# Two-block transformer on one core: earlier rows, inputs by quarters, a divided scan, a moved gated product, norms spread out, and another order for a block inverse

## The chip, the cores and the metric

The kernel runs on one core of one Trainium2 chip, in one launch. The metric is the device time in microseconds (us), the median of several runs. Lower is better.

## The reference, cut to what matters

The input is one sequence of 1024 tokens of width 1024, with 16 meta tokens in front in the first block. All numbers are fp32.

First block: `h = rms_norm(x)`, `proj = h @ w_in` gives two sets of queries and keys (4 heads of 64), values (4 heads of 128) and the state-space input `u` (512 wide). Attention is the difference of two causal softmaxes, `probs(q1,k1) - lam * probs(q2,k2)`, and is normed per head. The state-space branch (32 groups of 16 channels, 64 complex states each) is

```
x_t = ab * x_(t-1) + bb u_t        (complex, per state)
y   = c_re x_re - c_im x_im + d u
y   = gelu(y);  y = y * sigmoid(y @ w_glu + b_glu);  y = rms_norm(y)
```

Both halves go through `w_out`, then come a residual with a post-norm and a gated feed-forward network of width 2816. The second block projects to 4 retention heads and 8 RWKV-7 heads of width 64 (the delta-rule recurrence over time), then again `w_o`, a feed-forward network of width 2816, a gated per-layer embedding and a final norm.

## The kernel before

Matmuls of activations with weights are three-pass: each operand is split into a high and a low part, and hi*hi, hi*lo and lo*hi are added. GpSimd (POOL) splits each weight unit (128x1024) as it lands: `split_to` issues one operation of L530 and one of L532 for a unit. There are 6 slots for units (`SLOTS`); SyncE loads the next unit when `unit_done` says that the unit six places earlier has been used. The order of units is `ORDER`.

All engines walk the same written-out list of steps. Each part of the work is a Python generator in each engine's program, and lists of events say whose next step is issued: `PROJ_EVENTS` for the near half of the projections together with the state-space tables, `HEAD_EVENTS` for the attention of the first 512 tokens (`attention(0)`, 69 steps, four to a unit of one head and 128 queries) mixed with the far half of the projections (`project_far`, 85 pieces) and the state-space steps, and `EVENTS` for three phases. Phase 1 is `heads_half(1)` with `first_dense(0)`, phase 2 `mixing(0)` with `first_dense(1)`, phase 3 `mixing(1)` with `dense_half(0)`; `dense_half(1)` comes last, alone. In a phase the list `FILLS` says how many steps of the dense side (one is 6 matmuls of 512 columns) follow each step of the other side. An engine executes its list strictly in order.

Opening. ScalarE (ACT) issues five loads of constants, six of state-space vectors, computes `lambda_value`, and only then issues the norm's gain and the first three rows of `first_norm`. POOL, PE and VectorE (DVE) wait for the five constants.

State-space work in the head stage. The input `u` of each of four column tiles goes from PSUM to `u_t` and to `u_scratch` in HBM. When all four are there, ACT issues 8 loads that bring the whole back turned as `u_in`, then the first `gt` (factors), which lies where `u_t` lay. Eight steps `states` make `xs` from `gt` and `u_in`. DVE alone scans `xs` over 130 positions, as 10 runs of 13: `run_powers`, `scan_within` (12 steps of 4 operations over 128x320), `scan_ends` (9 of 4 over 128x32), `scan_spread` (4 parts of 8 over 128x432), in 11 steps, one after each attention step from the 27th on. Then PE makes eight output groups, and ACT stores them in `y_scratch`.

Gated product. `glu(0)` and `glu(1)` load the outputs (32 loads each), apply gelu (ACT), form the low part `yl` (DVE), multiply with `w_glu` (PE, 48 matmuls), and apply sigmoid, product, norm and a split into `act_hi` and `act_lo`. `glu(0)` is the first thing of phase 1; of the dense side 8 steps (`mix_product`, attention's half of `w_out`) go ahead of it. `attention(1)` loads its operands when `glu(0)` has ended.

Norms. `mix_norm`, `residual_half` and `dense_norm` are latency chains between ACT, DVE and PE in 6 steps (`NORM_STEPS`).

RWKV. `rwkv(h)` treats 8 units, each 128 tokens of 4 heads, in 13 steps. In each, the inverse of a 64x64 unit triangular matrix (in 16x16 blocks first) is a product of powers: `rw_level0` to `rw_level3` form X^2, X^4 and add to `inv`. `chunk_products` is a group of 8 products of 64x64 whose operands and result lie in the same half of the partitions; `rw_merge` and `rw_off_product` are groups that cross the halves.

## Time and profile before

| | |
|---|---|
| median of 3 runs | 3672.29 us (3667.94 to 3681.34) |
| the profiled execution | 3670.09 us, its span 3668.3 us |
| PE busy | 3158.4 us, 86% of the span |
| PE weight loads | 2439.6 us, 67% |
| DVE busy | 1767.3 us, 48% |
| ACT busy | 947.7 us, 26% |
| POOL busy | 1973.4 us, 54% |
| mean granted clock of PE | 0.92 |

The busy shares are averages over stages with different limits. The stages, from the start: opening to 57 us, near projections to about 208, head stage to about 590, phase 1 to about 1270, phase 2 to about 2190, phase 3 to about 3142, and the last half alone.

### The profile page before, as it was taken

The numbers are of one execution on the slowest core, as the hardware profiler recorded it, in microseconds if no ns is written. First come the engines' busy times: TensorE is split into PE (matmuls) and PEld (weight loads), VectorE is DVE, ScalarE is ACT, GpSimd is POOL, SyncE is SP. The second block draws the span as 40 slices with busy tenths as digits, with TensorE's granted clock in tenths as the row PEclk, the third lists the DMA queues.
The fourth block names the chain that finished last, engine by engine and source line by source line (L and its number), as shares of the span: only waits on it lengthen the run. The fifth ranks groups of instructions, "written<-read, shape, count | busy, mean of one in ns | idle before, by whom it ended". The sixth has DMA issues, their size and how long they took to land.

```text
span 3668.3 us, 47977 instructions
## 1 busy us (share of the span) xinstructions
PE 3158.4 (86%) x19536; PEld 2439.6 (67%) x19536; DVE 1767.3 (48%) x2367; ACT 947.7 (26%) x1665; POOL 1973.4 (54%) x1076
## 2 busy tenths in 40 slices
PE   5996496599998768988899997998899998799997
PEld 4674364476776556766677775677677776687885
DVE  6623833344443552566556554285556555422233
ACT  3111022332332232122233323313233332300012
POOL 4720222255455464755566655574666665568773
PEclk9887697799999888999999998999999999899998
DMA  4334133222222234322222223432222221322321
GB/s 139 105 98 75 33 100 116 69 68 77 75 69 66 89 118 135 122 78 75 67 76 67 82 100 124 139 108 64 80 77 75 75 87 64 121 92 92 98 93 63
DMA packets 154412, 325.76 MB, mean 89 GB/s; under 512 B 34417, under 2 KB 71473, under 8 KB 154193
## 3 DMA queue, kind: packets, MB, share of 16 engines
q1 hardware_dynamic: 58752, 213.94, 18.3%
q10 hardware_dynamic: 95440, 108.76, 9.6%
q8 instruction: 155, 2.54, 0.3%
q14 instruction: 65, 0.52, 0.0%
HBM read 279.78 MB, written 42.86 MB: 88 GB/s over the span
## 4 chain that ended last, share of the span: by engine, by line
PE 71%; DVE 18%; ACT 4%; ACTq 2%; DMA 2%; issue 2%; DVEq 0%
PE ps L1712 29%; PE ps L1741 12%; PE ps L1753 11%; PE ps L1943 2%; PE ps L1572 2%; DVE acc_dense L2130 2%; PE ps L1452 1%; DVE ffh_lo L2804 1%; DVE act_lo L2130 1%; PE ps L1482 1%; DVE local L2130 1%; PE ps L1492 1%; ACTq L898 1%; DVE added L2130 1%; DVE rq L2130 1%
## 5 line engine op out<-in xcount | busy, mean ns | idle before, releaser
L530 POOL TENSOR_TENSOR w_hi<-w_raw,ones 128x1024 fp32r<-128x1024 f32 x408 | 806.7, 1977 | 1396.3 <-DMA w_raw<-weights 1381.8
L532 POOL TENSOR_TENSOR w_lo<-w_raw,w_hi 128x1024 fp32r<-128x1024 f32 x408 | 1003.2, 2459 | 32.0
L1712 PE MATMUL ps<-act_hi,w_hi 128*128 128x512 f32 x1696 | 707.8, 417 | 6.5 <-DVE act_lo L2130 6.5
L1712 PE MATMUL ps<-act_lo,w_hi 128*128 128x512 f32 x1696 | 681.8, 402 | 0.0
L1712 PE MATMUL ps<-act_hi,w_lo 128*128 128x512 f32 x1696 | 676.6, 399 | 0.0
L1712 PEld LDWEIGHTS ps<-act_hi,w_hi 128*128 128x128 f32 x1696 | 326.6, 193 | 100.0 <-issue 17.0
L1712 PEld LDWEIGHTS ps<-act_hi,w_lo 128*128 128x128 f32 x1696 | 325.9, 192 | 75.9
L1712 PEld LDWEIGHTS ps<-act_lo,w_hi 128*128 128x128 f32 x1696 | 326.2, 192 | 67.4 <-issue 1.7
L2130 DVE TENSOR_TENSOR acc_dense<-acc_dense,ps 128x512 f32<-128x512 f32 x352 | 242.0, 688 | 243.5 <-PE ps L1741 185.2
L1741 PE MATMUL ps<-w_hi,ffh_hi 128*128 128x512 f32 x704 | 297.8, 423 | 67.1 <-DVE acc_dense L2130 65.9
L634 ACT ACT_TABLE_LOAD x204 | 261.7, 1283 | 301.7 <-PE ps L1712 100.2
L1741 PE MATMUL ps<-w_hi,ffh_lo 128*128 128x512 f32 x704 | 284.3, 404 | 0.0
L1741 PE MATMUL ps<-w_lo,ffh_hi 128*128 128x512 f32 x704 | 283.4, 403 | 0.0
L1753 PE MATMUL ps<-w_hi,act_hi 128*128 128x512 f32 x640 | 262.9, 411 | 20.9 <-DVE act_lo L2130 13.4
L1753 PE MATMUL ps<-w_hi,act_lo 128*128 128x512 f32 x640 | 257.2, 402 | 0.0
L1753 PE MATMUL ps<-w_lo,act_hi 128*128 128x512 f32 x640 | 256.8, 401 | 0.0
L2800 DVE TENSOR_TENSOR ff_f<-ff_f,ps 128x512 f32<-128x512 f32 x88 | 60.5, 687 | 315.9 <-PE ps L1712 315.0
L1741 PEld LDWEIGHTS ps<-w_hi,ffh_hi 128*128 128x128 f32 x704 | 137.7, 196 | 111.2 <-DVE acc_dense L2130 79.3
L2218 DVE TENSOR_REDUCE small<-ps 128x1 f32<-128x144 f32 (+7 forms) x64 | 49.6, 774 | 304.5 <-PE ps L1574 304.3
L1753 PEld LDWEIGHTS ps<-w_hi,act_hi 128*128 128x128 f32 x640 | 124.5, 195 | 54.0 <-DVE act_lo L2130 13.1
L1741 PEld LDWEIGHTS ps<-w_lo,ffh_hi 128*128 128x128 f32 x704 | 137.8, 196 | 31.4
L1741 PEld LDWEIGHTS ps<-w_hi,ffh_lo 128*128 128x128 f32 x704 | 138.0, 196 | 25.8
(389 smaller groups left out, 4573.2 us busy)
## 6 DMA issues: line engine op xcount, KB each, us to landing
w_raw<-weights SPq DMA_DIRECT2D x408, 512.0 KB, 3.5
rw<-rw_t ACTq DMA_DIRECT2D x24, 256.0 KB, 2.3
rw<-lora_t ACTq DMA_DIRECT2D x24, 256.0 KB, 2.0
row<-x ACTq DMA_DIRECT2D x8, 512.0 KB, 3.5
row_dense<-x ACTq DMA_DIRECT2D x8, 512.0 KB, 3.6
res<-row_dense ACTq DMA_DIRECT2D x8, 512.0 KB, 2.6
row_mix<-res ACTq DMA_DIRECT2D x8, 512.0 KB, 7.2
res<-row_mix ACTq DMA_DIRECT2D x8, 512.0 KB, 3.4
```

The source lines that it names most:

```text
L530: pool.tensor_tensor(w_hi[:, s], raw, ones[:, 0:1].to_broadcast([P, 1024]), MUL).then_inc(w_hi_made, 1)
L532: pool.tensor_tensor(w_lo[:, s], raw, w_hi[:, s].bitcast(F32), SUB).then_inc(w_ready, 1)
L634: return act.activation(out, in_, func, **kw)
L898: act.dma_start(y_raw[SG * j:SG * j + SG, m], y_view[:, :, 8 * m + j, c0:c0 + BANK // OCT]).then_inc(y_landed, 16)
L1572: mm = pe.matmul(out[:, c:c + w], q, k[:, META + c:META + c + w], start=True, stop=True)
L1712: mm = pe.matmul(out, ws[w][:, s, P * k:P * k + P], acts[a][:, k, x], start=(k, w, a) == (0, 0, 0), stop=(k, w, a) == (KT - 1, 1, 0))
L1741: mm = pe.matmul(ps[:, 2 + n % 2, :], ffh[a][:, m % 4, P * k:P * k + P], ws[w][:, s, BANK * j:BANK * j + BANK], start=(m % 2, w, a) == (0, ...
L1753: mm = pe.matmul(ps[:, kinds[2] + k, :], source[a][:, 2 * uu + kk, x], ws[w][:, pos % SLOTS, BANK * kk:BANK * kk + BANK], start=(uu, kk, w ...
L1943: mm = pe.matmul(ps[head(c), 4 + b, n * u:n * u + n], lhs[head(c), u], rhs[head(c), u], start=True, stop=True)
L2130: give(dve.tensor_tensor(out, a, b, op), signal)
L2218: give(dve.tensor_reduce(small[:, col:col + 1], score_rows(h, u, br), X_AXIS, ALU.max, negate=True), s_max)
L2800: give(dve.tensor_tensor(ff_f[:, m % 2], ff_f[:, m % 2], ps[:, 1, :], MUL), ff_prod)
```

## The change

1. The rows and the gain of the first norm are loaded before the constants, and `first_norm` comes before `lambda_value` on ACT and DVE.
2. `u_in` is loaded by quarters, each as soon as its column tile is stored. The `states` steps begin at head step 13 instead of 18. PE waits for the quarter that it needs.
3. The scan is divided by pairs of groups: DVE takes 10 of 16, POOL 6 of 16. It has 13 parts instead of 11, from head step 21, and the outputs start at step 38 and come every third step. POOL splits a weight unit between its parts.
4. `glu(0)` is issued within the head stage, at head steps 60, 63, 65 and 67, with tiles of its own and PSUM banks 2 and 3; `w_glu` for it comes in `ORDER` directly after the second half's query and key units.
5. Phase 1: the rest of `mix_product` is spread over 9 attention steps, and `mix_norm(0)` goes one step for each attention step. Phase 2: `mix_norm(1)` goes one step for each of the first six tiles of `rw_projection`, as it already is in phase 3.
6. The inverse is formed otherwise: identities are added to the powers in place, and pairs of factors are multiplied. All groups but one are `side_products`, which cross the halves of the partitions. There is one more level (`rw_level4`), and a unit has 14 steps.

```diff
-    SCAN_PARTS = 11
+    SCAN_PARTS = 13
+    VECTOR_PAIRS = 10
...
-    NORM_STEPS, RET_STEPS, RW_STEPS = HALF + 2, 4 * HALF + 1, 13 * NT + 4
+    NORM_STEPS, RET_STEPS, RW_STEPS = HALF + 2, 4 * HALF + 1, 14 * NT + 4
+    heads_starts = [[]] * (ATT_STEPS + 1) + [[U_GLU, U_GLU + 1]] + [[]] * (GLU_STEPS - 2)
...
     def fills_heads(ahead, through, rest):
-        return [ahead, 0, 0, 0] + [ahead] + spread(through - 2 * ahead, ATT_STEPS - 1) + [8, 4, 4, rest - through - 16]
+        return [ahead] + spread(8 * HALF - ahead, 9) + [1] * NORM_STEPS + spread(through - 8 * HALF - NORM_STEPS, ATT_STEPS - 10 - NORM_STEPS) + [8, 4, 4, rest - through - 16]
...
-             2: fills([10, 8, 6, 6, 4, 4], [0] * RW_TILES, len(first_starts)),
+             2: fills([8, 8, 6, 6, 4, 0], [1] * NORM_STEPS + [0] * (RW_TILES - NORM_STEPS), len(first_starts)),
...
+        states, scan, outputs = 13, 21, 38
+        at = [states + b for b in range(TB)] + [scan + n for n in range(SCAN_PARTS)] + [outputs - 1] + [outputs + 3 * b for b in range(TB)]
+        gated = (60, 63, 65, 67)
...
+    ORDER = [(0, u) for u in range(U_V, U_GLU)] + [(0, u) for u in range(U_V)] + [(1, u) for u in range(U_V, U_GLU)] + [(0, U_GLU), (0, U_GLU + 1)]
...
+        def scan_within(steps):
+            x = xs[:, :, own, 1:NOCT + 1].rearrange("p r q (i j) -> p r q i j", j=RUN)
+            now, other = [a.rearrange("p (r q i) -> p r q i", r=2, q=owned) for a in own_tmp(2 * owned * BLOCKS)]
+            for j in steps:
+                mul(now, x[:, :, :, :, j - 1], factor(0))
+                mul(other, x[:, ::-1, :, :, j - 1], factor(1))
+                mul(now, now, other, op=ADD)
+                mul(x[:, :, :, :, j], x[:, :, :, :, j], now, op=ADD)
...
+        split_to(20)
+        pool.wait_ge(ssm_x, TB)
+        pool.wait_ge(factors_ready, 2)
+        for part in range(3):
+            scan_within(range(1 + 4 * part, 5 + 4 * part))
+            split_to(21 + part)
+        scan_ends()
+        for n in range(owned // 2):
+            scan_spread(VECTOR_PAIRS + 2 * n, n == owned // 2 - 1)
+            split_to(25 + n)
...
+                    if s == 1 and m:
+                        load_inputs(m - 1)
...
+        def load_inputs(m):
+            spills_landed(m % 2)
+            act.wait_ge(ssm_landed, 16 * (6 + OCT * m))
+            for e in range(OCT):
+                act.dma_start(u_in[SG * e:SG * e + SG, 8 * m:8 * m + 8], t["u_scratch"][m, :, e, :].rearrange("(g h) c -> h g c", h=SG)).then_inc(ssm_landed, 16)
...
+                if b == 0:
+                    spills_landed(0, 1)
+                    load_input_factors(0)
...
-            act.wait_ge(ssm_scanned, 1)
+            act.wait_ge(ssm_scanned, 2)
...
+        for n in range(3):
+            load_row(0, n)
+        act.dma_start(gain_first[:, :], t["pre_mix_g"].partition_broadcast(P)).then_inc(gain_landed, 16)
         load_consts()
         load_ssm()
...
+        first_norm()
+        lambda_value()
...
+                if h == 0 and m >= 2:
+                    pe.wait_ge(glu_sig, m - 1)
...
+                        if (h, j, uu, k) == (0, 0, 0, 2):
+                            pe.wait_ge(glu_root, 1)
...
+        def side_products(lhs, rhs, at, before, after):
+            for j in range(2):
+                for side in range(2):
+                    for c in range(2):
+                        rows = head(c ^ side * before)
+                        mm = pe.matmul(ps[head(c ^ side * after), 6 + side, at + CH * j:at + CH * j + CH], lhs(rows, side, j), rhs(rows, side, j), start=True, stop=True)
+            return mm
...
         def rw_level1(v):
-            chunk_products(3, xp, xt[1])
-            chunk_products(2, xt[1], xp)
-            mark(chunk_products(1, xt[1], inv), rw_mm, nth("mm", "sq1", v))
+            pe.wait_ge(rw_act, nth("act", "x1", v))
+            side_products(of_side(zi, 1), of_side(zi, 0), 0, 1, 0)
+            mark(side_products(of_side(zi, 0), of_side(zi, 1), P, 1, 0), rw_mm, nth("mm", "sq1", v))
...
         def rw_level3(v):
-            mark(chunk_products(2, xt[1], inv), rw_mm, nth("mm", "sq3", v))
+            pe.wait_ge(rw_dve, nth("dve", "sums", v))
+            side_products(of_side(zi_next, 1), of_units(xt), 0, 0, 1)
+            for side in range(2):
+                for j in range(2):
+                    for c in range(2):
+                        at = P * (1 + side) + CH * j
+                        mm = pe.matmul(ps[head(c), 6, at:at + CH], zi[head(c), side, 0, j], inv[head(c), 2 * side + j], start=True, stop=True)
+
+        def rw_level4(v):
+            pe.wait_ge(rw_act, nth("act", "uv", v))
+            mark(side_products(lambda rows, side, j: uv[rows, 3 * side, j], lambda rows, side, j: uv[rows, 1 + side, j], 0, 1, 0), rw_mm, nth("mm", "sq4", v))
```

## Rows read from the trace of the kernel before

**Rows 1.** Busy time by stretch: us, PE, PEld, DVE, ACT, POOL busy (x), PEclk, DMA share, GB/s

```profile
0.00:57.00 57.00, 16.75 (x72) 13.48 (x72) 34.39 (x31) 26.77 (x57) 30.00 (x16) 1.00 0.47 158
...
340.00:460.00 120.00, 64.00 (x237) 43.17 (x235) 96.76 (x189) 14.46 (x46) 27.32 (x12) 0.67 0.13 40
...
590.00:630.00 40.00, 16.86 (x57) 11.94 (x58) 20.83 (x20) 17.47 (x21) 15.53 (x7) 0.75 0.29 93
...
1582.00:2190.00 608.00, 548.65 (x5335) 428.85 (x5336) 357.51 (x505) 188.39 (x298) 352.10 (x235) 0.95 0.23 71
```

**Rows 2.** Timeline of the opening: start, us, what, idle before and releaser

```profile
11.59 2.01 DVE L2130 TENSOR_TENSOR lam_parts<-lam_parts 128x128 f32<-128x128 f32 x1 [10.72 <-DMA lam_parts<-lam_vectors]
...
21.02 5.34 DVE L2137 SCALAR_TENSOR_TENSOR xn<-row,small,gain_first 16x1024 f32<-16x1024 f32 x2 [3.21 <-ACT small L634]
...
57.51 0.29 PEld L1492 LDWEIGHTS ps<-w_hi,act_hi 128*128 128x128 f32 x1 [3.16 <-DVE act_lo L2130]
```

**Rows 3.** Timeline of the head stage, ACT's queue and PE, the return of the inputs

```profile
295.80 9.04 ACTq L753 DMA_DIRECT2D u_in<-u_scratch  x8
...
317.40 2.00 PE L1540 MATMUL ps<-u_in,gt 128*64 128x130 f32 x16 [24.34 <-DMA gt<-gt_scratch]
...
453.64 0.77 PE L1555 MATMUL ps<-u_in,m_t 128*128 128x130 f32 x2 [4.49 <-DMA m_t<-kd_scratch]
```

**Rows 4.** Timeline of DVE in the scan, a step alone, two operations beside POOL, a spread

```profile
349.69 0.18 DVE L2373 COPY px<-a_step 128x16 f32<-128x16 f32 x1 [0.17 <-ACT xs L634]
...
360.06 1.44 DVE L2130 TENSOR_TENSOR local<-xs,a_step 128x320 f32<-128x320 f32 x2
361.53 0.49 DVE L2130 TENSOR_TENSOR local<-local 128x320 f32<-128x320 f32 x1
362.06 0.73 DVE L2130 TENSOR_TENSOR xs<-xs,local 128x320 f32<-128x320 f32 x1
...
364.34 2.02 DVE L2130 TENSOR_TENSOR local<-local 128x320 f32<-128x320 f32 x1
...
420.09 0.61 DVE L2130 TENSOR_TENSOR spread_tmp<-spread_tmp 128x432 f32<-128x432 f32 x1
```

**Rows 5.** Operations of POOL's line L544: duration ns min/median/max, first and last start

```profile
L544 POOL TENSOR_TENSOR fold<-id,small x32: 400/404/726, 1710.9 to 3075.4; 128x128 f32<-128x128 f32 x32
...
L544 POOL TENSOR_TENSOR sq<-kk x16: 613/615/615, 1687.7 to 3016.7; 128x256 f32<-128x256 f32 x16
...
L544 POOL TENSOR_TENSOR off<-n_t,kmask x16: 729/742/1171, 1708.8 to 3072.6; 128x256 f32<-128x256 f32 x16
```

**Rows 6.** Timeline of the near projections, DVE and POOL on tables: alone, then together

```profile
85.33 0.95 DVE L2130 TENSOR_TENSOR cab_s<-pw_s,c_t_s 128x288 f32<-128x288 f32 x2
...
104.57 1.63 POOL L544 TENSOR_TENSOR g_tmp_s<-pw_s,bb_s 128x256 f32<-128x256 f32 x2
...
104.96 1.56 DVE L2130 TENSOR_TENSOR cab_s<-pw_s,c_n_s 128x288 f32<-128x288 f32 x2
```

**Rows 7.** Timeline of the gated product, ACT's queue and PE

```profile
574.74 15.44 ACTq L898 DMA_DIRECT2D y_raw<-y_scratch  x32
...
600.31 0.79 PE L1649 MATMUL ps<-yh,w_hi 128*128 128x512 f32 x1 [12.35 <-DVE yl L2130]
...
629.51 0.80 PE L1753 MATMUL ps<-w_hi,act_hi 128*128 128x512 f32 x1 [9.13 <-DVE act_lo L2130]
```

**Rows 8.** Timeline of PE, the first and last waits around the three norms

```profile
685.38 1.94 PE L1690 MATMUL ps<-ident,xn_dense 128*128 128x128 f32 x8 [13.80 <-DVE xn_dense L2137]
...
723.19 0.80 PE L1712 MATMUL ps<-act_hi,w_hi 128*128 128x512 f32 x1 [3.71 <-DVE act_lo L2130]
...
1373.23 1.94 PE L1690 MATMUL ps<-ident,xn_dense 128*128 128x128 f32 x8 [13.96 <-DVE xn_dense L2137]
```

**Rows 9.** Chain of waits, in order of time: retention's first projections and the tiles' start in phase 3

```profile
1491.35 85.03 PE ps L1753 x366
...
2258.20 5.56 PE ps L1712 x24
...
2377.43 86.60 PE ps L1753 x366
```

**Rows 10.** Timeline of PE in an RWKV unit: groups within a half, then across the halves

```profile
1844.71 0.68 PE L1943 MATMUL ps<-xt_b,xp 64*64 64x64 f32 x16
1845.22 0.63 PE L1943 MATMUL ps<-xp,xt_b 64*64 64x64 f32 x16
1845.69 0.63 PE L1943 MATMUL ps<-inv,xt_b 64*64 64x64 f32 x16
```

**Rows 11.** Timeline of PE in the same unit, the off-diagonal products and what follows

```profile
1870.53 0.46 PE L1995 MATMUL ps<-inv,n_t 64*64 64x64 f32 x16
1870.82 0.41 PE L1995 MATMUL ps<-ident,inv 64*64 64x64 f32 x16
1871.16 0.50 PE L1712 MATMUL ps<-act_hi,w_hi 128*128 128x512 f32 x1
```

More of the change, by code:

```diff
@@ L497, in build @@
         for step, n in zip(mix, FILLS[phase]):
-            ORDER += [u if isinstance(u, tuple) else (h, u) for u in step]
+            ORDER += [(h, u) for u in step]
             EVENTS[phase].append(("mix", len(ORDER)))
@@ L585, in mixing @@
                     rw_keys(v + 1)
-                for _ in range(7):
+                for _ in range(8):
                     yield
@@ L1371, in _ @@
             pass
-        heads = attention(0)
-        far = project_far()
+        heads, far, gated = attention(0), project_far(), glu(0)
         for side in HEAD_EVENTS:
-            next({"heads": heads, "ssm": states, "far": far}[side])
+            next({"heads": heads, "ssm": states, "far": far, "glu": gated}[side])
         for _ in far:
+            pass
+        for _ in gated:
             pass
@@ L2108, in _ @@
             pass
-        heads = attention(0)
-        far = project_far()
+        heads, far, gated = attention(0), project_far(), glu(0)
         for side in HEAD_EVENTS:
-            next({"heads": heads, "ssm": states, "far": far}[side])
+            next({"heads": heads, "ssm": states, "far": far, "glu": gated}[side])
         for _ in far:
+            pass
+        for _ in gated:
             pass
@@ L2413, in scan_spread @@
                 tt(one, one, two, ADD if ri else SUB)
-                tt(out, out, one, ADD, signal if ri else dve_step)
+                if last and ri:
+                    post(dve.tensor_tensor(out, out, one, ADD), ssm_scanned)
+                else:
+                    tt(out, out, one, ADD)
         def ssm():
@@ L2429, in ssm @@
             yield
-            for part in range(4):
-                scan_within(range(1 + 3 * part, 4 + 3 * part))
+            for part in range(6):
+                scan_within(range(1 + 2 * part, 3 + 2 * part))
                 yield
@@ L2435, in ssm @@
                 yield
-            for part in range(4):
-                scan_spread(part, ssm_scanned if part == 3 else dve_step)
+            for q0, q1 in ((0, 3), (3, 6), (6, 8), (8, VECTOR_PAIRS)):
+                scan_spread(q0, q1, q1 == VECTOR_PAIRS)
                 yield
@@ L2883, in _ @@
             pass
-        heads = attention(0)
-        far = project_far()
+        heads, far, gated = attention(0), project_far(), glu(0)
         for side in HEAD_EVENTS:
-            next({"heads": heads, "ssm": states, "far": far}[side])
+            next({"heads": heads, "ssm": states, "far": far, "glu": gated}[side])
         for _ in far:
+            pass
+        for _ in gated:
             pass
```

209 lines of the change are left out of this document (123 added, 86 removed), and 6 rows, old and new, of the table STAGES.

## The prediction

> **What bounds the kernel now.** I read the busy times by stretch first, to see where PE, busy for 86% of the span, is not the bound. The opening runs with 17 us of PE work in 57 us; in the stretch 340 to 460 PE is busy for 64 us of 120 while DVE is busy for 97, and the granted clock is 0.67; the gated product holds 17 us of PE work in 40; the RWKV stretch of phase 2 has PE busy for 549 of 608 us at a clock of 0.95 [rows 1]. So time is to be had in two ways: where PE waits, by giving it other work or an earlier release, and in the RWKV stretches, where PE is nearly always at work, only by less PE work. Then I read the timeline at each waiting place for what ends the wait. The sum is made against the profiled execution, 3670.1 us with a span of 3668.3; the median of the runs is 3672.3, 2.2 above it, and I carry the difference.
>
> **The opening.** The constants release DVE at 11.6, but the first `xn` starts at 21.0, since gain and rows are issued only after `lambda_value`; PE's projections start at 57.5 [rows 2]. Thereafter the nine tiles take 36.5 us, 4.1 each, set by DVE and ACT beside POOL's splits, and that stays. Afterwards the rows are there before the constants. They now stand in front of them in ACT's queue: 64 KB, twice 512 KB and 512 KB of gain. The stretch moved 158 GB/s on the mean [rows 1]; at the queue's best (about twice that, an estimate from the share 0.47 in the same row) 1.6 MB take 5 us. So DVE starts at about 11.6 + 4 to 5 = 16, and gains 5. `lambda_value` and the exponent of the step sizes move behind the norm on DVE and ACT, 4 us of work that hides under the first value products. Bounds: 0 (the constants come 9 late) and 9 (they come at 11.6 as now). I take **5**.
>
> **Inputs by quarters.** PE waits 24.3 us for the eight loads of `u_in` (9.0 us to issue them alone) and the first `gt` [rows 3]. Three quarters now go out while column tiles are still being projected. What is late next: the first `gt` overlays `u_t`, so it waits for the last store of `u`; ACT then issues eight quarter loads (8 of about 0.5 = 4 us), copies and stores `u_t`, waits about 2 for the landing and as much for `gt`. PE has 3 us of other work there, so about 9 are left. The last quarter is issued one head step before PE needs it, 4 us to issue and 4 to land, against 4 us of cover: about 5 more. ACT's exponents queue behind these issues, and PE's scores behind them; the same 32 small pieces of time were one block of 9 before. 24 - 14 = **10**; bounds 4 (all four quarters delay the scores) and 20 (no wait is left but `gt`).
>
> **The scan.** It runs from 349.7 [rows 4] to the first output at 453.6 [rows 3], 104 us for 11 head steps. A step of `scan_within` undisturbed is 1.44 + 0.49 + 0.73 and gaps, 2.76 us; beside a split of POOL single operations go from 0.49 to 2.0 [rows 4]. DVE's own part was 7 (powers) + 33 + 8 + 20 (32 operations of 0.61) = 68 us undisturbed, some 83 as it ran. With 10 pairs of 16: 200 elements instead of 320 scale the step to about 1.9, so 7 + 23 + 8 (the ends are all fixed cost) + 13 = 51.
> POOL's part: an operation of 128 elements takes 0.40, one of 256 takes 0.61 with a broadcast or a single source and 0.74 with two full ones [rows 5]. For 120 elements 0.39 and 0.43, for 216 0.55 and 0.65, for 12 about 0.21, each with 0.08 between. Steps: 12 x 1.95 = 23, ends 9 x 1.2 = 11, spreads 3 x 5.4 = 16, together 50 us, plus six units to split at 4.4.
> Together they slow each other: two operations of DVE over 288 elements take 0.95 alone and 1.56 when POOL works on tables, which itself goes from 1.3 to 1.63 [rows 6]. That is a factor of 1.65 for DVE and 1.2 at most for POOL. While POOL works 55 us, DVE loses some 22: 51 + 22 + 10 for the splits = 83, as much as before. So the division itself brings nothing by these rows.
> The lock is the term that a page would put otherwise. The Trainium skill (SBUF — State Buffer, Who interferes with whom) says that a DVE instruction with two SBUF inputs and a GpSimd one that reads SBUF exclude each other for the whole instruction. By that rule the two parts add up, 44 + 50 + 7 and the splits, and the stretch would be about 15 us longer than by the factor above. The rows show less than full exclusion.
> What is late next: POOL. After its steps it must split the 23rd unit, whose slot is free only when the far values are done at head step 30, about 68 us into the stretch; then ends, spreads and four splits (11 + 16 + 18 and 5 for disturbance), so that `ssm_scanned` reaches 2 at about 119 and the tables land at 125. PE could be at step 38 at about 112. So PE waits about 13 there. In exchange 17 head steps lie in the stretch instead of 11. Against the old order, in which the extra five steps (3 us each) came before it and one (4 us) after: 125 - 104 - 15 - 4 = +2. I take a scan worth **-2**, bounds -22 (POOL's strided operations cost 1.5 times these rows) and +20 (DVE and POOL hardly meet).
>
> **The gated product in the head stage.** Before: from the 32 loads at 574.7 to the second part of `mix_product` at 629.5, 55 us with 14 of mix in them, so 41 [rows 7]. After: its products still take 12 to 13 us. ACT issues the loads at head step 60, 15.4 us in which no exponent is made; PE has two steps or 8 us of cover, 8 to 10 stay. At step 63 gelu, copy and `yl` stand before the products, 7.5 us as now; at 65 the squares, about 5. The end of its chain (9 us in [rows 7]) lies under attention's half of `mix_product`, but `attention(1)`'s loads, which that hid, now stand open for about 5. Sum 13 + 9 + 7.5 + 5 + 5 - 6 for the tail of attention that overlaps = 33 to 34. Gain **8**, bounds -6 (nothing overlaps) and 20. Elsewhere the edit costs nothing: its tiles and banks are its own, and its weights come two places earlier in a queue that is ahead of PE there.
>
> **The norms.** In phase 1 PE stands from 671.6 (685.4 less the wait of 13.8) to 723.2, 52 us with only 1.7 attention steps in them [rows 8]. Six attention steps now lie between the norm's steps: 4.3 more, of some 2.2 us of PE work each, **9**; bounds 0 (they are latency chains of the same two engines) and 20. In phase 2 the stretch from the end of `mix_product` (1373.2 - 14.0 = 1359.3) to retention's first product at 1491.4 is 132 us; the same work in phase 3, where the norm is already spread over the tiles, runs from 2258.2 to 2377.4, 119 us [rows 8, 9]. The difference is 13, less about 4 for the last part of `act_lo`, which four mix-norm steps no longer cover: **9**, bounds 5 and 13.
>
> **The inverse.** Groups within a half start 0.51 and 0.47 us apart [rows 10]; groups across the halves start 0.29 and 0.34 apart [rows 11]. Before: 8 groups of the first kind, 8 x 0.49 = 3.9 us a unit. After: 7 of the second and 1 of the first, 7 x 0.30 + 0.49 = 2.6. With one more switch of work, 1.2 us a unit, 16 units: 19 us, in stretches where PE is busy for 90% [rows 1]. DVE loses one operation a unit, ACT's copies get wider, about 0.8 us more a unit, in slack. The fill goes from 2.05 to 1.9 dense pieces a step, 2.7 us, against chains of at most 1.5 in a step; table loads or a split can make one of them longer. I take **19**, bounds -8 (each unit waits half a microsecond more) and 24.
>
> Sum: 5 + 10 - 2 + 8 + 9 + 9 + 19 = 58 us. 3670.1 - 58 = 3612, with 2.2 for the median **3614 us**.
>
> **The rivals.**
> A, chance 0.15: the lock. DVE and POOL exclude each other, POOL's half ends later still, the scan costs 22 instead of 2: 3634. For it: the factor 4 of a single DVE operation beside a split [rows 4]; against it: the factor 1.65 beside short operations.
> B, chance 0.13: the fourteenth step. The inverse is bound by its chain, not by PE, and brings nothing: 3633. For it: the list is strictly in order; against: PE is 90% busy there.
> C, chance 0.10: overlaps work better than I count. The gated product and the norm hide well and the scan is worth +15: 3614 - 17 - 12 - 8 = 3577 to 3595.
> D, the other side, chance 0.03: POOL's strided scan operations. If the 108 operations take on the mean over 1.0 us instead of 0.46, POOL's part comes 60 us later and PE stands at head step 38; from there on the change is slower. At 1.25 us it would be 3614 + 85 = 3699.
> E, chance 0.04: the gains of the first 700 us vanish together because DVE bounds that part whatever the order, leaving norms of phase 2 and half of the inverse: 3672 - 18 = 3654, no difference that counts.
> My forecast, that all terms come near their values: 0.55.
>
> **How the numbers follow.** The range takes in A, B and most of C: 3583 to 3645. A difference under 0.5% (18 us) is about what a measurement of this kernel can't tell from none, so faster means under 3654: the forecast, A, B, C and half of E, 0.91, and I keep 0.89 for what I have not seen; same 0.07; slower 0.04.
>
> **What would show it.** First `xn` near 16 and the first projection near 52. A wait of PE of 5 to 12 us before the first group of `gt`, no longer 24. Both DVE and POOL at work after it, DVE's 200-element operations at 0.6 to 0.8 us; POOL's last spread later than DVE's; a PE wait of about 13 us before the first output. About 33 us of the gated product in PE's waits between head steps 60 and 68. The norm of phase 1 with six attention steps in about 52 us. Phase 2 from the end of the mix to retention in about 123 us. RWKV stretches shorter by 9 to 10 us each. The prediction is wrong if POOL is done before DVE (then better), if PE waits over 30 us for the scan, or if the RWKV stretches don't shrink.

## The result and the profile after

The changed kernel takes 3699.97 us (median of 11 runs) against 3675.55 us for the kernel before in the same rounds (11 runs). One of the eleven took 4394.91 us at a granted clock of 0.673 and is left out of the ratio. The ratio is 1.0075, interval 1.0051 to 1.0099: slower by 0.75%, or 28 us, where the prediction had 3614 us, 1.7% faster. The profiled execution has a span of 3694.5 us at a granted clock of 0.912.

Busy time by stretch in the changed kernel, in the columns of [rows 1]. The last row is the stretch from phase 2's first mix product to retention's first product:

```profile
0.00:57.00 57.00, 18.29 (x76) 14.73 (x77) 33.99 (x30) 25.48 (x56) 32.75 (x16) 1.00 0.47 157
...
340.00:460.00 120.00, 83.06 (x281) 55.87 (x281) 91.86 (x167) 14.99 (x49) 79.80 (x116) 0.69 0.16 49
...
590.00:630.00 40.00, 30.41 (x106) 21.42 (x105) 19.54 (x20) 12.75 (x17) 8.79 (x4) 0.80 0.13 41
...
1303.60:1547.50 243.90, 157.83 (x616) 120.01 (x617) 66.44 (x70) 85.63 (x138) 104.28 (x46) 0.82 0.32 110
```

The same stretch of the kernel before:

```profile
1291.10:1491.40 200.30, 153.33 (x617) 116.05 (x617) 71.20 (x70) 62.96 (x120) 105.10 (x46) 0.87 0.39 134
```

PE has the same work to do (616 and 617 matrix products), yet the stretch is 43.6 us longer; ACT is busy for 22.7 us more in it. PE's own busy time grows by 4.5 us, with a granted clock of 0.82 instead of 0.87, so at most that much of the 43.6 is the clock; the rest is waiting. The other parts look as intended: in 340 to 460 PE is busy for 83 us instead of 64, in 590 to 630 for 30 instead of 17. (These slices don't hold quite the same work in both kernels, so they show that PE waits less there and not how much time is won.)

The opening, the inputs and the gated product in the timeline of PE: the first value product (before at 57.5, [rows 2]), the first two groups of `gt` (before one wait of 24.3, [rows 3]), the first output (453.6), the first gated product (600.3, wait 12.4, [rows 7]) and the first mix product. In the kernel before, 14 us of the mix product lie ahead of the gated product, and the rest starts at 629.5, so 620.4 is to be compared with 615.5: by these two traces the changed kernel is 5 us late here, not 9 early. (The trace of `inverse_alone`, the same kernel up to this point, has 639.1 for 629.5: one trace against another can be off by 10 us here.)

```profile
55.46 0.80 PE L1560 MATMUL ps<-w_hi,act_hi 128*128 128x512 f32 x1 [2.75 <-DVE act_lo L2226]
...
286.69 2.00 PE L1607 MATMUL ps<-u_in,gt 128*64 128x130 f32 x16 [13.46 <-DMA gt<-gt_scratch]
...
314.99 2.00 PE L1607 MATMUL ps<-u_in,gt 128*64 128x130 f32 x16 [5.10 <-DMA gt<-gt_scratch]
...
440.56 0.46 PE L1622 MATMUL ps<-u_in,m_t 128*128 128x130 f32 x2 [0.65 <-DMA m_t<-kd_scratch]
...
588.49 0.80 PE L1719 MATMUL ps<-yh,w_hi 128*128 128x512 f32 x1 [6.67 <-DVE yl L2226]
...
620.40 0.76 PE L1826 MATMUL ps<-w_hi,act_hi 128*128 128x512 f32 x1 [1.02 <-DVE act_lo L2226]
```

Then the two norms. A turn is PE's transposition of a tile of normalised rows, which the next products need. PE's turns in the timeline, four of phase 1 and three of phase 2 (before: waits of 13.8 and 13.96 ahead of the first of each phase and 3.7 at the end, [rows 8]):

```profile
702.87 1.97 PE L1764 MATMUL ps<-ident,xn_dense 128*128 128x128 f32 x8 [10.31 <-DVE xn_dense L2233]
716.70 1.97 PE L1764 MATMUL ps<-ident,xn_dense 128*128 128x128 f32 x8 [11.64 <-DVE xn_dense L2233]
735.72 1.97 PE L1764 MATMUL ps<-ident,xn_dense 128*128 128x128 f32 x8 [12.39 <-DVE xn_dense L2233]
747.02 1.97 PE L1764 MATMUL ps<-ident,xn_dense 128*128 128x128 f32 x8 [4.89 <-DVE xn_dense L2233]
...
1403.65 1.97 PE L1764 MATMUL ps<-ident,xn_dense 128*128 128x128 f32 x8 [17.54 <-DVE xn_dense L2233]
1433.06 1.97 PE L1764 MATMUL ps<-ident,xn_dense 128*128 128x128 f32 x8 [19.52 <-DVE xn_dense L2233]
1463.10 1.97 PE L1764 MATMUL ps<-ident,xn_dense 128*128 128x128 f32 x8 [19.54 <-DVE xn_dense L2233]
```

In phase 2 the turns lie 29.4 and 30.0 us apart, with one tile of projection between them, and PE waits for 19.5 us of each. What fills such a step is to be read in ACT's timeline between 1412.6 and 1426 (the first load is for a Sigmoid of the low-rank part, the other four for Ln, Exp, Ln, Exp, the roots of the two norms):

```profile
1412.58 0.69 ACT L687 ACTIVATE rw_t<-ps,rw_vec_s 128x512 f32<-128x512 f32 x1 [10.38 <-PE ps L1785]
...
1414.77 1.28 ACT L687 ACT_TABLE_LOAD   x1 [1.50 <-DVE rw_t L2233]
1416.06 0.69 ACT L687 ACTIVATE lora_t<-ps,rw_vec_s 128x512 f32<-128x512 f32 x1
...
1417.15 1.06 ACT L687 ACTIVATE squares_first<-acc_mix 128x1024 bf16<-128x1024 f32 x1 [0.40 <-ACT lora_t L687]
...
1418.32 1.28 ACT L687 ACT_TABLE_LOAD   x1
1419.61 0.29 ACT L687 ACTIVATE small<-small 128x1 f32<-128x1 f32 x1
1419.92 1.28 ACT L687 ACT_TABLE_LOAD   x1
...
1421.22 0.20 ACT L687 ACTIVATE small<-small 128x1 f32<-128x1 f32 x1
...
1422.48 1.28 ACT L687 ACT_TABLE_LOAD   x1
...
1424.08 1.28 ACT L687 ACT_TABLE_LOAD   x1
...
1425.61 0.34 ACTq L1006 DMA_DIRECT2D row_dense<-x  x1
```

And from the chain of waits, behind it, up to the next turn:

```profile
1425.61 3.45 DMA row_dense<-x
...
1429.14 1.29 DVE acc_mix L2233
...
1430.45 1.24 DVE row_dense L2226
...
1431.71 1.30 DVE xn_dense L2233
...
1433.06 1.97 PE ps L1764 x8
```

The whole step is one closed loop with nothing beside it: turn and tile on PE from 1403.65 to 1412.5 (8.9), evacuation and mixing of the tile on ACT and DVE with its store (2.2), the low-rank part with one table load (2.4), the norm's squares and roots with four table loads (8.5), the landing of the row of x (3.5), DVE's three operations (3.9): 29.4. PE can't begin the next tile before the turn, because the turn stands in front of it in its list; ACT can't begin the squares before the tile, since the tile's evacuation stands in front of them in its own. That a spread norm is such a loop, and that the work laid between its steps makes it longer, is "theory N" in the expectations.

### The profile page after: what moved, and what is told of

Read it like the earlier page. It is cut to its first block, busy times and chain, and to the rows that moved or that the text cites. A ratio compares the mean times of both kernels' runs of the same rounds, so it can differ in the third digit from the quotient of the medians.

```text
span 3694.5 us, 48089 instructions
## 1 busy us (share of the span) xinstructions
PE 3161.0 (86%) x19536; PEld 2427.8 (66%) x19536; DVE 1730.8 (47%) x2351; ACT 972.8 (26%) x1691; POOL 2020.1 (55%) x1184
## 4 chain that ended last, share of the span: by engine, by line
PE 70%; DVE 18%; ACT 5%; ACTq 2%; issue 2%; DMA 2%; POOL 0%; DVEq 0%
PE ps L1785 29%; PE ps L1826 11%; PE ps L1814 11%; PE ps L1639 2%; DVE scan_tmp_vector L2226 2%; DVE acc_dense L2226 1%; DVE act_lo L2226 1%; ACT L687 1%; PE ps L1550 1%; DVE ffh_lo L2917 1%; DVE xn_dense L2233 1%; PE ps L1764 1%; PE ps L1520 1%; PE ps L1560 1%; DVE added L2226 1%
## 5 line engine op out<-in xcount | busy, mean ns | idle before, releaser
L534 POOL TENSOR_TENSOR w_hi<-w_raw,ones 128x1024 fp32r<-128x1024 f32 x408 | 798.6, 1957 | 1312.8 <-DMA w_raw<-weights 1293.4
L687 ACT ACT_TABLE_LOAD x214 | 274.6, 1283 | 281.2 <-PE ps L1785 111.3
L1764 PE MATMUL ps<-ident,xn_dense 128*128 128x128 f32 x192 | 44.7, 411 | 144.6 <-DVE xn_dense L2233 144.6
L1826 PEld LDWEIGHTS ps<-w_hi,act_hi 128*128 128x128 f32 x640 | 124.7, 195 | 48.5 <-issue 11.3
```

The costliest lines, as they stand in the source:

```text
L534: pool.tensor_tensor(w_hi[:, s], raw, ones[:, 0:1].to_broadcast([P, 1024]), MUL).then_inc(w_hi_made, 1)
L687: return act.activation(out, in_, func, **kw)
L1764: mm = pe.transpose(ps[:, 2 * (k % 2) + n // 4, P * (n % 4):P * (n % 4) + P], xn_dense[:, k % 2, P * n:P * n + P], ident[:, :])
L1826: mm = pe.matmul(ps[:, kinds[2] + k, :], source[a][:, 2 * uu + kk, x], ws[w][:, pos % SLOTS, BANK * kk:BANK * kk + BANK], start=(uu, kk, w ...
```

## The experiments

Each kernel ran in five rounds beside the kernel before. A saving is against the changed kernel where nothing else is said, in us of 3675. The kernels were timed in five groups on four chips, so they are compared by their ratios. A ratio has an interval of about ±0.0022 (±0.0036 for `scan_on_dve`), so a difference of two ratios has about ±0.003, 11 us.

### Both norms back, phase 2's norm back

Only the lists of dense pieces change (the kernel norm2_back has the second edit alone):

```diff
-        return [ahead] + spread(8 * HALF - ahead, 9) + [1] * NORM_STEPS + spread(through - 8 * HALF - NORM_STEPS, ATT_STEPS - 10 - NORM_STEPS) + [8, 4, 4, rest - through - 16]
+        return [2 * ahead] + spread(through - 2 * ahead, ATT_STEPS - 1) + [8, 4, 4, rest - through - 16]
...
-             2: fills([8, 8, 6, 6, 4, 0], [1] * NORM_STEPS + [0] * (RW_TILES - NORM_STEPS), len(first_starts)),
+             2: fills([10, 8, 6, 6, 4, 4], [0] * RW_TILES, len(first_starts)),
```

> The changed kernel with the steps of both mix norms put back to back, as in the kernel before; everything else of the change stays. Theory N (each spread step is a closed round trip PE, ACT, DVE, PE, and the work put between the steps stands in that round trip on ACT and DVE, so the steps get longer by more than PE's cover is worth): phase 2's stretch from the end of the mix product to retention's first product falls from about 184 us to about 134, the first feed-forward chunk of phase 1 comes 20 to 30 us sooner, and the time falls by 45 to 55, to about 3650. Rival O (the time lost in the two stretches is only moved, since attention's and the tiles' steps done in them need not be done later): within 10 us of 3700.

Measured: 3642.92 us, ratio 0.9913 [0.9891, 0.9934], 60 us saved (±12).

> The changed kernel with the norm steps of phase 2 alone put back to back. Theory N: 25 to 30 us less than the changed kernel, about 3672, and phase 1 as in the changed kernel. Rival O: no change in the whole, about 3700. Together with the kernel in which both are back this also gives phase 1's share: N says 20 to 25 us, O none.

Measured: 3650.75 us, ratio 0.9935 [0.9914, 0.9957]. Phase 2's spread norm alone costs 1.0075 - 0.9935, 51 us (±12), phase 1's 0.9935 - 0.9913, 8 us (±11). The stretch of phase 2, by the busy times of norm2_back:

```profile
1308.00:1508.30 200.30, 153.32 (x616) 115.97 (x616) 71.29 (x70) 63.04 (x120) 105.20 (x46) 0.87 0.39 134
```

Its length is that of the kernel before, to the tenth. From the first mix product of phase 1 to that of phase 2 the traces give 676.4 with the norm back to back (617.2 to 1293.6) and 683.2 and 683.5 with it spread (620.4 to 1303.6 in the changed kernel, 624.4 to 1308.0 in norm2_back): 7 us for phase 1. The kernel scan_on_dve below, also back to back, gives 680.1, so 3 to 7. Theory N holds for phase 2, with twice the size I had expected. For phase 1 the sign is only likely, and the size a third of the expected. There the norm itself is much longer: from the end of the mix product to the feed-forward network's first product are 70 us (686.6 to 756.5) where norms_back has 51 (671.0 to 722.4). Most of that comes back, because six of attention's steps are done in it.

### The inverse alone

The kernel before with the new inverse (side_products, one more step a unit) and nothing else:

```diff
-    NORM_STEPS, RET_STEPS, RW_STEPS = HALF + 2, 4 * HALF + 1, 13 * NT + 4
+    NORM_STEPS, RET_STEPS, RW_STEPS = HALF + 2, 4 * HALF + 1, 14 * NT + 4
...
-            chunk_products(3, x, xt[0])
-            mark(chunk_products(2, xt[0], x), rw_mm, nth("mm", "sq0", v))
+            side_products(x, of_units(xt), 0, 0, 1)
+            mark(side_products(of_units(xt), x, P, 0, 1), rw_mm, nth("mm", "sq0", v))
```

> The kernel before with the new inverse alone (seven of its eight product groups across the halves, fourteen steps a unit), the rest untouched. The prediction's term: 19 us less, 3656, about 1.2 a unit in both phases. Theory P (what the changed kernel's trace suggests, 2 us a unit in phase 2 and 0.3 in phase 3): 12 to 18 us less. Rival B (the units are bound by their chain): within 5 us of the kernel before.

Measured: 3647.32 us against 3671.5, ratio 0.9922 [0.9900, 0.9944], 21 to 37 us saved. From the first to the last turn of `yn` in each RWKV stretch, phase 2 then phase 3, seven unit periods each, by the busy times; first inverse_alone, then the kernel before:

```profile
1782.30:2166.70 384.40, 368.00 (x4093) 281.45 (x4092) 229.34 (x331) 132.41 (x214) 254.00 (x170) 0.98 0.23 74
2659.60:3120.20 460.60, 424.06 (x4330) 326.01 (x4328) 260.45 (x356) 148.02 (x248) 295.39 (x187) 0.97 0.24 76
```

```profile
1783.80:2182.50 398.70, 377.36 (x4072) 292.12 (x4070) 230.50 (x335) 127.21 (x206) 246.62 (x169) 0.97 0.22 71
2678.90:3141.90 463.00, 431.25 (x4314) 336.75 (x4312) 269.06 (x360) 142.47 (x238) 294.83 (x187) 0.96 0.24 76
```

PE has 9.4 and 7.2 us less work, 1.3 and 1.0 a unit period, near the 1.2 of the prediction. Phase 2 gives 14.3 us for it, since PE's idle time falls as well, from 21.3 to 16.4; phase 3 gives only 2.4, and there the idle time grows from 31.8 to 36.5. Why the two differ is not shown. The changed kernel shows the same, 383.6 and 461.0. The median's 24 us are more than the 17 of these stretches; where the others lie the traces don't settle.

### Where the loop is cut

Three edits on the changed kernel, each meant to take one piece out of the loop. The first loads the set that holds both functions ahead of each norm step:

```diff
             for step in range(NORM_STEPS):
+                if h == 0 and step:
+                    act.preload_act_table_set("natural_log_exp_and_others")
                 if step < HALF:
```

> The changed kernel with one line more: in phase 2, from the second norm step on, ACT loads the table set that holds both Ln and Exp ahead of each norm step. In the changed kernel a tile step of that stretch has five table loads of 1.28 us on ACT (one for the sigmoid, two each for Ln and Exp, twice). Theory T (the loads on ACT make up a good part of the 30 us of a step): three loads of five go, 3.8 us a step over four to five steps, 15 to 19 us less: 3682 to 3685. Rival (the step's length is set by the row's landing and by PE's tile, and ACT's loads hide under them): under 5 us less.

Measured: 3699.06 us, ratio 1.0071 [1.0048, 1.0093]. The edit missed its place: the half with h = 0 is normed in phase 1, so phase 2's norm was untouched, the 214 table loads stayed, and five were added in phase 1. The run doesn't test the theory for phase 2. It does show that loads lie on phase 1's path too: the turns there are 15.0, 20.1 and 12.2 us apart, 1 us more each than the 13.8, 19.0 and 11.3 of the changed kernel. With h == 1 in its place:

> The changed kernel with the combined table set loaded ahead of each norm step of phase 2 (the run one_table made this edit in phase 1's norm, where no other table comes between, and the number of loads stayed at 214). Theory T: the loads of a step fall from five to two, each 1.28 us on ACT and on the chain, 15 to 19 us less than the changed kernel. Rival (they are beside the landing): under 5 us. If the number of loads stays at 214 the run says nothing.

Measured: 3692.99 us, ratio 1.0054 [1.0034, 1.0074]. Of the 214 table loads 201 are left, and five asked for by the edit come to them, so eight less in all. In time 8 us (±11) less; the stretch of phase 2 in the trace is 231.1 us instead of 243.9, and the distance of two turns in PE's timeline is 26.4 us where it was 30.0:

```profile
1429.66 1.97 PE L1766 MATMUL ps<-ident,xn_dense 128*128 128x128 f32 x8 [15.85 <-DVE xn_dense L2235]
1456.05 1.97 PE L1766 MATMUL ps<-ident,xn_dense 128*128 128x128 f32 x8 [15.91 <-DVE xn_dense L2235]
```

That is 3.6 us a step for three loads less of 1.28, as theory T (the table loads are on the path) says. These three are an eighth of the step. The time saved is less than the 15 to 19 us expected; by the trace it is 13.

The late turn has PE turn the rows a step later, behind the next tile:

```diff
-                if 1 <= step <= HALF:
-                    k = step - 1
+                late = (c, h) == (1, 0)
+                if 1 + late <= step <= HALF + late:
+                    k = step - 1 - late
```

> The changed kernel (both norms spread) with one thing else: in phase 2 PE turns the rows of a norm step one step later, that is behind the next tile's products. Theory N says that a step of 30 us is one closed loop: tile on PE 7 us, its evacuation on ACT and DVE 3 us, ACT's squares and roots 8.6 us with four table loads in them, the row's landing 3.5 us, DVE's three products 3.9 us, PE's turn 2 us. With the turn one tile later PE's 7 us lie beside the rest: four steps of 30 become four of about 20 to 23, 25 to 40 us less than the changed kernel, 3660 to 3675. Rival (the step is as long as ACT's own work, or PE's granted clock falls so that nothing is won): within 8 us of 3700.

Measured: 3683.84 us, ratio 1.0023 [1.0005, 1.0041]. Again the edit took hold in phase 1 alone, whose norm has h = 0. The ratios give 19 us (±11) saved. The trace shows 10 of them, in phase 1: from mix product to mix product 672.9 (623.1 to 1296.1) instead of 683.2. In phase 2 the turns stayed 28.5 and 29.6 apart and the stretch 244.1 long.

The early row requests the row of x at the end of the step that frees its buffer, in both phases:

```diff
-                    if k < 2:
-                        act.wait_ge(dense_xn, gx + k + 1)
-                        act.wait_ge(res_stored[k], 16 * (2 * h + 1))
-                        load_input(h, k + 2)
...
+                if 1 <= step <= 2:
+                    k = step - 1
+                    act.wait_ge(dense_xn, gx + k + 1)
+                    act.wait_ge(res_stored[k], 16 * (2 * h + 1))
+                    load_input(h, k + 2)
                 yield
```

> As the one before, and the third and fourth row of x of a mix norm are requested one norm step earlier, at the end of the step that frees their buffer, in both phases. Theory N: two waits of 3.5 us in each phase go, so 7 us less in phase 2 and up to 7 less in phase 1 than with the late turn alone: 3650 to 3665. Rival (the landing was beside ACT's work anyway): the same as with the late turn alone.

Measured: 3656.88 us, ratio 0.9945 [0.9925, 0.9965], 29 us (±10) less than with the late turn of phase 1 alone, where I had expected 14. The traces show 11 less in phase 2 (232.7 for 244.1) and 13 in phase 1 (659.8 for 672.9). Phase 2's turns in PE's timeline:

```profile
1405.04 1.97 PE L1766 MATMUL ps<-ident,xn_dense 128*128 128x128 f32 x8 [13.44 <-DVE xn_dense L2235]
1428.84 1.97 PE L1766 MATMUL ps<-ident,xn_dense 128*128 128x128 f32 x8 [13.70 <-DVE xn_dense L2235]
```

23.8 us, 6 less: not only the landing leaves the loop (3.5) but DVE's scaling and addition as well (2.5), which then run beside ACT's squares (at 1423.4 to 1425.9, while ACT's second squares and load run from 1423.2 to 1425.6). Now the late turn in both phases (late = c == 1), with the early row:

> The changed kernel with the turn of the rows one step later in both phases, and the rows of x requested one norm step earlier. This is the test of phase 2 that the run turn_late did not make: that edit applied to the norm of the other half, which lies in phase 1, and phase 2's steps stayed at 28.5 to 29.6 us. With the early row alone they were 23.2 and 23.8 us. Theory N (a step is a closed loop through PE's tile): with the turn behind the next tile PE's 7 to 9 us drop out of each step of 23, so the steps fall to 14 to 17 us, 20 to 30 us less in phase 2, and the kernel comes to 3628 to 3640. Rival (ACT's own work, 15 us a step with its five table loads, and the waits of ACT for PE keep the step long): 10 us less at most, 3647 or more.

Measured: 3629.79 us, ratio 0.9878 [0.9855, 0.9902]. The steps are 15.4 us:

```profile
1376.18 1.97 PE L1766 MATMUL ps<-ident,xn_dense 128*128 128x128 f32 x8 [8.48 <-DVE xn_dense L2235]
...
1391.63 1.97 PE L1766 MATMUL ps<-ident,xn_dense 128*128 128x128 f32 x8 [5.62 <-DVE xn_dense L2235]
...
1406.98 1.97 PE L1766 MATMUL ps<-ident,xn_dense 128*128 128x128 f32 x8 [6.34 <-DVE xn_dense L2235]
```

With PE's tile out of the loop the step falls from 23.8 to 15.4, within the 14 to 17 expected. What is left is ACT's own list: from one row request (1391.65) to the evacuation of the next tile (1406.70) it waits for under 4 us and spends 6.4 on its five loads. The combined set and the late turn were not run together. The kernel is 72 us (±12) faster by the ratios than the changed one for two edits that alter no arithmetic. The stretch of phase 2 is then 200.2 us, in busy times:

```profile
1276.10:1476.30 200.20, 156.31 (x617) 118.90 (x617) 68.15 (x70) 85.65 (x138) 106.18 (x46) 0.88 0.40 134
```

That is just the 200.3 of the norm back to back. Over all traces this stretch is the finest measure of the loop: 243.6 to 244.1 us where it is whole, 231.1 and 232.7 with one piece cut out, 199.7 and 200.2 with the turn late and the row early, 200.2 to 200.4 back to back, and 196.7 to 197.3 back to back with the early row. Spread and mended, phase 2's norm costs what it did before; there is no gain in it.

### The gated product and the scan

Both on the kernel with both norms back. The first calls the gated product behind attention:

```diff
-        gated = (60, 63, 65, 67)
+        gated = ()
```

> The kernel with both norms back, and the first half's gated product not between attention's steps but behind the last of them. The prediction's term (8 us gained by laying it into attention, bounds -6 and 20): 5 to 20 us more than with both norms back (3643), so 3648 to 3663. Rival (its loads and activations delay attention by as much as they hide): within 4 us of 3643.

Measured: 3650.73 us, ratio 0.9924 [0.9896, 0.9951], 4 us (±13) more than norms_back. Too small to be told from nothing; it is no loss.

The second gives the whole scan to DVE:

```diff
-    VECTOR_PAIRS = 10
+    VECTOR_PAIRS = 16
...
-            pe.wait_ge(ssm_scanned, 2)
+            pe.wait_ge(ssm_scanned, 1)
```

> The kernel with both norms back and the whole scan on DVE again (16 pairs instead of 10, the same number of steps), POOL only splits. The prediction's term (the division is worth -2, bounds -22 and 20): within 5 us of 3643. Rival G (DVE and POOL share the work well, POOL is done before the outputs): 8 to 25 us more. Rival A (the lock): 10 to 20 us less.

Measured: 3631.18 us, ratio 0.9867 [0.9832, 0.9903], 17 us (±15) less than norms_back. DVE's costliest groups in the scan, first of the changed kernel (10 pairs beside POOL), then of scan_on_dve (16 pairs alone): busy, mean ns:

```profile
L2226 DVE TENSOR_TENSOR scan_tmp_vector<-xs,a_step 128x200 f32<-128x200 f32 x24 | 17.2, 715 | 0.8
...
L2226 DVE TENSOR_TENSOR xs<-xs,scan_tmp_vector 128x200 f32<-128x200 f32 x12 | 7.6, 630 | 0.4
L2226 DVE TENSOR_TENSOR scan_tmp_vector<-scan_tmp_vector 128x200 f32<-128x200 f32 x12 | 7.3, 608 | 0.4
```

```profile
L2216 DVE TENSOR_TENSOR scan_tmp_vector<-xs,a_step 128x320 f32<-128x320 f32 x24 | 17.0, 707 | 0.8
...
L2216 DVE TENSOR_TENSOR xs<-xs,scan_tmp_vector 128x320 f32<-128x320 f32 x12 | 8.7, 721 | 0.4
...
L2216 DVE TENSOR_TENSOR scan_tmp_vector<-scan_tmp_vector 128x320 f32<-128x320 f32 x12 | 5.9, 492 | 0.4
```

The twelve steps take DVE 32.1 us for 200 elements and 31.6 us for 320. POOL took over three eighths of the work and DVE was not relieved at all in these steps. Over the whole of 334 to 460 DVE is busy for 97.4 us with the division and 94.5 without. Two more pairs of kernels, each equal but for the scan, tested whether it shows in time. all_mended is late_both_early_row with the scan on DVE; the two "mixed" kernels have phase 1's norm spread with the late turn and phase 2's back to back:

> Both norms spread with the late turn and the early rows (0.9878 of before with the divided scan), and the scan on DVE alone. If the division of the scan costs 10 to 17 us, as the first comparison gave (0.9913 against 0.9867, 17 us by the medians, 10 us by the start of the mix product in the traces), this kernel comes to 0.983 to 0.985, 3610 to 3622 against 3675, and its mix product of phase 1 begins 6 to 10 us sooner than with the divided scan. If that comparison was chance (the division is worth nothing, as the prediction had it): 0.987 to 0.989. Against the kernel with phase 2's norm back to back (0.9854) it also tells what spreading is worth in phase 2 at best: the traces say nothing, 200 us for the stretch either way.

Measured: 3623.99 us, ratio 0.9874 [0.9851, 0.9898], against 0.9878 for late_both_early_row: 1.5 us (±12).

> Phase 1's norm spread with the late turn, phase 2's norm back to back, early rows, and the scan divided between DVE and POOL as in the changed kernel. With the next kernel, which differs in the scan alone and runs in the same rounds, this is the third pair on the division: the first gave 17 us for DVE alone, the second 1.5 us. If the division is a loss of its own it is 8 us or more slower than the next kernel; the prediction's term (-2 us) says under 5 us.

Measured: 3620.42 us, ratio 0.9852 [0.9831, 0.9872].

> As the one before, with the scan on DVE alone (the same program as best_mixed, timed again beside its counterpart): 0.985 of before, 3617 us; and 8 us or more faster than the divided one if the division is a loss of its own, under 5 us if it isn't.

Measured: 3617.65 us, ratio 0.9832 [0.9810, 0.9853], 7 us (±11) by the ratios, 3 by the medians. The three pairs give 17, 1.5 and 7 us for DVE alone, 9 on the mean (±8). The traces say the same from another side. Up to the first mix product of phase 1 all kernels with the same scan, and with the gated product within attention, are the same program; that product starts at 613.5 to 624.4 in the nine traces with the division (mean 620.2) and at 609.0 to 619.7 in the five with DVE alone (mean 612.6), 8 us sooner (±6). The deciding pair by itself shows the opposite order (613.5 and 619.7), and the 8 us that I had set for it were not reached. The division brings nothing, and a loss of some 8 us is likely.

### The best version

Early rows with the norms back to back and the scan on DVE:

> The kernel with both norms back and the scan on DVE alone (0.9867 of before), and the rows of x of a mix norm requested one norm step earlier. Theory: two waits of 3 to 5 us for a row in each phase's norm are shortened, which were 5.1 and 2.9 us of DVE's waiting in phase 2 of the kernel before: 5 to 12 us less, 3611 to 3618 against 3672. Rival (the chain goes over ACT's squares just as long): within 4 us of 0.9867.

Measured: 3636.13 us, ratio 0.9887 [0.9861, 0.9914], against 0.9867 without: no gain in time (7 us more, ±16), though its trace has the stretch of phase 2 3.5 us shorter (196.7 for 200.2).

> Scan on DVE, early rows, phase 2's norm back to back, but phase 1's norm spread as in the changed kernel and with the late turn. Against the kernel of the same call with both norms back it tells what spreading is worth in phase 1 once its steps are no closed loop. Theory N (PE then has attention's work beside the norm, 9 us by the prediction's term): 0 to 9 us less. Rival (attention's steps done there are missing as cover later): the same or up to 8 more.

Measured: 3620.51 us, ratio 0.9854 [0.9834, 0.9873], and 0.9832 when run again as mixed_on_dve. From mix product to mix product phase 1 takes 662.6 us (610.6 to 1273.2) with the norm spread, turned late and fed early, and 673.2 (609.5 to 1282.7) in scan_back_early_row. So spreading pays 11 us in phase 1 once its loop is cut, near the 9 of the prediction; the ratios of these two kernels, timed side by side, give 12 (±12). This version, with phase 2's norm back to back, beats the kernel before by 1.5 to 1.7% and the changed kernel by 2.2 to 2.4%.

## Why the prediction was wrong

**The step that failed** is the term for the norm of phase 2: "In phase 2 the stretch from the end of `mix_product` ... to retention's first product at 1491.4 is 132 us; the same work in phase 3, where the norm is already spread over the tiles, runs from 2258.2 to 2377.4, 119 us", and from it a gain of 9, bounds 5 and 13. It is not the same work. Phase 3's spread norm squares `acc_dense` once and scales it; its turns are 12.7 us apart and PE waits 2.2 us for each, as the turns in its timeline show (changed kernel):

```profile
2313.63 1.97 PE L1764 MATMUL ps<-ident,xn_dense 128*128 128x128 f32 x8 [2.21 <-DVE xn_dense L2233]
2326.36 1.86 PE L1764 MATMUL ps<-ident,xn_dense 128*128 128x128 f32 x8 [2.21 <-DVE xn_dense L2233]
```

The mix norm has two norms in a row, with an addition of a row of x between them that has to land in one of two buffers. In place of the overlap that the term assumed, a step of the spread mix norm is a closed loop of 29.4 to 30.0 us with the tile in it. Measured, the term is a loss of 51 us (±12) by the runs (44 in the trace) instead of a gain of 9. Had it come out as forecast, the change would have been some 30 us faster than the kernel before: this term alone turned the sign. Both bounds were taken from the one comparison, so neither could show that it was of unlike things; a sum over the instructions of one step could have.

**The norm of phase 1**: predicted 9, bounds 0 and 20; measured a loss of 8 (±11), 3 to 7 in the traces. The lower bound was argued ("they are latency chains of the same two engines") but set at nothing, while the steps put between add to the same chain. The norm with its six attention steps was to take 52 us and took 70. With the late turn and the early rows the term is +11 in the traces, so here the overlap that was forecast exists and only the loop hid it.

**The inverse**: predicted 19, bounds -8 and 24; measured 24 by the medians, 29 by the ratio (21 to 37). PE's saving per unit came as worked out (1.0 to 1.3 against 1.2). That it would show in both phases alike, "9 to 10 us each", did not hold: 14 and 2. That the total comes out near the forecast is in part luck.

**The scan**: predicted -2, measured -9 (±8). The reasoning stood: DVE's work with 10 pairs beside POOL is what 16 pairs took. POOL's operations on 120 elements took 0.47 to 0.54 and its ends 0.26, where 0.39 to 0.43 and 0.21 had been taken: a fifth to a quarter more, far from rival D. But PE's wait before the first output, predicted at 13, was 0.65: POOL was done at 427.0, 13 us ahead of the first output. POOL was not late against DVE either, whose last scan operation ended at 427.3; alone, in scan_on_dve, DVE was done at 423.7. The lock, rival A, was priced at 20 us more; all that the scan lost beyond the forecast is 7. In the timeline of DVE, then POOL, of the changed kernel:

```profile
357.17 2.49 DVE L2226 TENSOR_TENSOR scan_tmp_vector<-xs,a_step 128x200 f32<-128x200 f32 x2
359.70 2.37 DVE L2226 TENSOR_TENSOR scan_tmp_vector<-scan_tmp_vector 128x200 f32<-128x200 f32 x1
```

```profile
357.44 1.94 POOL L534 TENSOR_TENSOR w_hi<-w_raw,ones 128x1024 fp32r<-128x1024 f32 x1
359.46 2.39 POOL L536 TENSOR_TENSOR w_lo<-w_raw,w_hi 128x1024 fp32r<-128x1024 f32 x1
```

DVE's pair ends at 359.66, when POOL's first operation is over (359.38), its next one at 362.07, when the second is (361.85): an operation of 0.5 us lasts as long as POOL's of 2.4. The Trainium skill (SBUF — State Buffer, Who interferes with whom) says that a DVE instruction with two SBUF inputs contends with a GpSimd one that reads SBUF, that the lock is exclusive, and that the order of issue decides who blocks. These rows agree with it better than my factor of 1.65, which was read from operations of like length, where exclusion and sharing look much the same.

**Opening, inputs, gated product**: predicted 5, 10 and 8. `xn` began at 16.6, as predicted, but the first value product came only 2 us earlier; where the rest went is not shown. The one wait of 24.3 became 13.5 and 5.1, 5.7 less. The gated product's place is worth 4 (±13). Together that is 12 instead of 23, and it fits with the runs: norms_back is 3 us (±11) faster than inverse_alone, which would be these 12 less the scan's 9.

The sum by measured terms, gains positive: 12 - 9 - 8 - 51 + 26 (between the inverse's 24 and 29) = -30, against -28 by the ratio of 1.0075; the terms have uncertainties of 8 to 13 each, so the close agreement is luck. No rival let the norm of phase 2 lose, and the chance given to "slower" lay nearly all on POOL. The chances of the rivals counted as "faster" add up to 0.95 and not to the 0.91 written there; it changes nothing in the argument.

## What to carry to other kernels

Before a serial chain is laid between other work "as cover", write out one round of it engine by engine in program order: if the cover's own evacuation stands ahead of the chain's next link on the same engine, the cover lengthens the chain instead of hiding it: here a link of about 9 us and a tile of 7 on PE became a step of 30. The cure is an order, not a place: consume the chain's result one piece of cover later, and request its inputs one round earlier. And when a term is taken from "the same work elsewhere in the trace", compare the instructions of both first.

## What the runs showed of the hardware

A set of ACT's function tables that holds two functions has to be asked for again after every function of another set. In the spread norm a Sigmoid runs in each step. After it Ln and Exp each drew a load of 1.28 us, four a step, also in the second pair, with no Sigmoid between it and the first. Yet one set holds both, and the norm back to back needs one load in all (at 1359.99 in the kernel before). Asking for that set ahead of the step brought the step's loads from five to two. The Trainium skill (ScalarE: Activation LUTs, What ACT_TABLE_LOAD costs) gives about 1283 ns for the load and about 2.66 us in all for every switch to a different set. The first figure agrees with the 1.28 of the rows; the second doesn't here: from the end of one small operation (1419.90) to the start of the next behind a load (1421.22) are 1.32 us, and three loads less made a step 3.6 us shorter, 1.2 each.
